# State layer of a decoder step: both prompt tiles in one sequence, running sums by one product of 512 columns

**Trace summary.** How to read it: one execution, slowest core, us unless ns; L and a number is a source line. 1 busy time by engine, 2 the same in 40 slices (tenths; PEclk the granted TensorE clock), 3 DMA queues, 4 the chain that set the end, 5 groups by cost and what they waited for, 6 DMA issues and landing times.

```text
span 1875.4 us, 32458 instructions
## 1 busy us (share of the span) xinstructions
PE 1828.9 (98%) x10990; PEld 1575.2 (84%) x10990; DVE 1477.1 (79%) x1808; ACT 1225.9 (65%) x1600; POOL 199.5 (11%) x233
## 2 busy tenths in 40 slices
PE   7999999999999999999999999999999999999997
PEld 7998899999899777988788888888888888888786
DVE  7698476663698568546898998889988898889898
ACT  6686264433575254335787878878788787887785
POOL 3022120001244411201200000000000000000100
PEclk9999999999999999999999999999999999999999
DMA  7646969654444931785999999999999999999994
GB/s 298 242 146 257 364 241 418 216 169 146 155 157 134 348 111 70 270 312 191 366 391 378 370 347 402 355 384 367 373 380 360 364 377 374 379 364 360 402 384 187
DMA packets 151109, 558.39 MB, mean 298 GB/s; under 512 B 16496, under 2 KB 16496, under 8 KB 149696
## 3 DMA queue, kind: packets, MB, share of 16 engines
q1 hardware_dynamic: 139392, 508.71, 72.7%
q10 hardware_dynamic: 6976, 28.97, 3.8%
q0 software_dynamic: 4608, 19.13, 2.7%
HBM read 520.74 MB, written 36.00 MB: 297 GB/s over the span
## 4 chain that ended last, share of the span: by engine, by line
PE 86%; DVE 7%; ACT 2%; DMA 2%; issue 1%; POOL 1%; SPq 0%; ACTq 0%; DVEq 0%; POOLq 0%
PE ps L2490 10%; PE ps L2494 10%; PE ps L2489 10%; PE ps L1974 10%; PE ps L1975 10%; PE ps L1976 9%; PE ps L2524 6%; PE ps L2528 6%; PE ps L2523 6%; DVE w_lo L1249 1%; PE ps L2502 1%; DVE w_lo L1857 1%; PE ps L2315 1%; DMA raw<-in_experts 1%; PE ps L2115 1%
## 5 line engine op out<-in xcount | busy, mean ns | idle before, releaser
L1857 DVE TENSOR_TENSOR w_lo<-raw,w_hi 128x1024 fp32r<-128x1024 f32 x666 | 786.7, 1222 | 57.4 <-ACT w_hi L1157 54.3
L1157 ACT ACTIVATE w_hi<-raw 128x1024 fp32r<-128x1024 f32 x666 | 702.3, 1061 | 174.1 <-PE ps L2494 66.7
L2489 PE MATMUL ps<-w_hi,xe_hi 128*128 128x512 f32 x896 | 356.7, 398 | 0.5 <-DVE xe_lo L1276 0.5
L2490 PE MATMUL ps<-w_hi,xe_lo 128*128 128x512 f32 x896 | 355.4, 397 | 0.0
L802 ACT ACTIVATE w_hi<-raw 128x1024 fp32r<-128x1024 f32 x212 | 220.0, 1051 | 139.9 <-PE ps L1976 96.0
L1249 DVE TENSOR_TENSOR w_lo<-raw,w_hi 128x1024 fp32r<-128x1024 f32 x212 | 267.2, 1271 | 54.6 <-ACT w_hi L802 54.2
L2494 PE MATMUL ps<-w_lo,xe_hi 128*128 128x512 f32 x896 | 281.6, 395 | 0.0
L1974 PE MATMUL ps<-h_hi,w_hi 128*128 128x288 f32 x928 | 276.8, 298 | 3.7 <-DVE w_lo L1249 2.6
L1975 PE MATMUL ps<-h_lo,w_hi 128*128 128x288 f32 x928 | 275.0, 296 | 0.0
L1976 PE MATMUL ps<-h_hi,w_lo 128*128 128x288 f32 x928 | 274.9, 296 | 0.0
L2494 PEld LDWEIGHTS ps<-w_lo,xe_hi 128*128 128x128 f32 x896 | 168.2, 188 | 40.9
(11 more groups left out here) (453 smaller groups left out, 2533.0 us busy)
## 6 DMA issues: line engine op xcount, KB each, us to landing
raw<-in_experts SPq DMA_DIRECT2D x672, 512.0 KB, 5.5
raw<-in_stream SPq DMA_DIRECT2D x253, 512.0 KB, 4.7
rest<-in_stream SPq DMA_DIRECT2D x28, 512.0 KB, 7.7
x_rows<-zeros ACTq DMA_DIRECT2D x1, 13824.0 KB, 60.0
out_ssd_s<-s_new ACTq DMA_DIRECT2D x16, 512.0 KB, 6.5
home<-in_stream SPq DMA_DIRECT2D x8, 512.0 KB, 7.2
xs<-x_rows POOLq DMA_DIRECT2D x8, 512.0 KB, 5.0
y_rows<-ye POOLq DMA_DIRECT2D x8, 512.0 KB, 7.3
```

What stands on the lines that cost most here:

```text
L1157: act.activation(w_hi[:, (NSPLIT + p) % HL, :], raw[:, slot, :], ACT.Copy) \
L1857: dve.tensor_tensor(w_lo[:, (NSPLIT + p) % HL, :], raw[:, (NRING + p) % RAW, :], w_hi[:, (NSPLIT + p) % HL, :].bitcast(F32), ALU.subtract) \
L2489: pe.matmul(out, xe_hi[:, ka * P:(ka + 1) * P], w_hi[:, k, w], start=ka == 0, stop=False)
L2490: pe.matmul(out, xe_lo[:, ka * P:(ka + 1) * P], w_hi[:, k, w], start=False, stop=False)
```

**Starting point.**

| | before |
|---|---|
| median of 3 runs | 1880.83 us (1880.43 to 1887.21) |
| profiled execution, its own time | 1877.05 us |
| span of the profiled execution | 1875.4 us |
| PE busy | 1828.9 us (98%) |
| DVE busy | 1477.1 us (79%) |
| ACT busy | 1225.9 us (65%) |
| POOL busy | 199.5 us (11%) |
| chain that ended last | PE 86%, DVE 7%, ACT 2%, DMA 2% |

**Computes.**

```python
A_cs = jnp.cumsum(A, axis=-1)
L = jnp.exp(segsum(A))
CB = jnp.einsum('bclgn,bcsgn->bcgls', Cm, Bm)
y_diag = jnp.einsum('bcgls,bgecls,bcsgep->bclgep', CB, L, X)
decay_states = jnp.exp(A_cs[..., -1:] - A_cs)
states = jnp.einsum('bclgn,bgecl,bclgep->bcgepn', Bm, decay_states, X)
...
y_off = jnp.einsum('bclgn,bcgepn,bgecl->bclgep', Cm, states, jnp.exp(A_cs))
y = (y_diag + y_off).reshape(b, nc * Q, g, e, p)[:, :T]
...
y = y * jax.nn.silu(z.astype(jnp.float32))
yg = y.reshape(B, T, SSD_GROUPS, D_INNER // SSD_GROUPS)
yg = yg * lax.rsqrt(jnp.mean(yg * yg, axis=-1, keepdims=True) + EPS)
y = (yg.reshape(B, T, D_INNER) * norm_g.astype(jnp.float32)).astype(h.dtype)
return y @ w_out, s_new, conv_new
```

**Modification.** Both prompt tiles become one sequence of 16 head blocks. The transposes of tile 1, its C.B product and the carried state of tile 0 stand between the blocks of tile 0 (`BETWEEN`). The running sums `acs` are turned once by two products, multiplied by a 0/1 pattern and split in two halves that lie in the upper and lower 64 rows of one tile, so that one product of 128 rows and 512 columns gives the sums of four heads; the mask is added by one product of 512 columns. `eb` and `ce` have two buffers. The squares of two groups are summed before the last head blocks; scaling and splitting in front of the output projection go in pieces of 2 or 4 tiles; GpSimd works in quarters of 128x512. The carried state no longer has a buffer `s_b` of its own. `FILL` is zero, so `unread` adds no products in the head blocks; those of the other places stay.

```diff
+BETWEEN = {2: [(("xt", 1, 0), "dve")], 3: [(("xt", 1, 1), "dve")],
+           4: [(("xt", 1, 2), "dve"), (("state", 0, 0), "act")], 5: [(("xt", 1, 3), "dve"), (("state", 0, 1), "act")],
+           6: [(("state", 0, 2), "act")], 7: [(("state", 0, 3), "act"), (("bt", 1), "act"), (("cb", 1), "dve")]}
+
+GN_AT = 16
+
+FILL = (0, 0)
+
+EARLY_SUMS = 2
...
-    for t in range(2):
-        if t:
-            p += [(("xt", t, i), "dve", 0) for i in range(4)]
-        p += [(("bt", t), "act", 0), (("cb", t), "dve", 0)]
-        if t == 0:
-            p += [("y off turn", "dve", 0)]
-        for hb in range(10):
-            if hb < 8:
-                p += [(("ab", t, hb), "act", 0)] + [(("state ab", hb), "act", 0)] * (t == 1)
-            if hb >= 2:
-                p += [(("y", t, hb - 2), "dve", 0)]
-        if t == 0:
-            p += [(("state", t, g), "act", 0) for g in range(GROUPS)]
-    p += [("gn", "act", 0)] + [(("gn all", g), "dve", 0) for g in range(GROUPS)]
+    p += [(("bt", 0), "act", 0), (("cb", 0), "dve", 0), ("y off turn", "dve", 0)]
+    for k in range(18):
+        if k < 16:
+            p += [(("ab", k // 8, k % 8), "act", 0)] + [(("state ab", k % 8), "act", 0)] * (k >= 8)
+        if k == GN_AT:
+            p += [(("gn", 0), None, 0)]
+        if k >= 2:
+            p += [(("y", (k - 2) // 8, (k - 2) % 8), "dve", 0)]
+        p += [(key, eng, 0) for key, eng in BETWEEN.get(k, ())]
+    p += [(("gn", KD - 1), "act", 0)] + [(("gn all", g), "dve", 0) for g in range(GROUPS)]
...
-        tri_r = at("tri_r", [P], F32R, S[9] + 8576)
-        adt_s = [at("adt_hi", [3, HEADS], F32R, dt_off + 1472), at("adt_lo", [3, HEADS], F32R, dt_off + 1856)]
-        eb = at("eb", [512], F32, S[10] + 4096)
-        ce = at("ce", [512], F32, S[10] + 6144)
+        eb = [at(f"eb{i}", [512], F32, (S[10] + 4096, S[2])[i]) for i in range(2)]
+        ce = [at(f"ce{i}", [512], F32, (S[10] + 6144, S[2] + 2048)[i]) for i in range(2)]
+
+        halves = at("halves", [512], F32R, tail)
+        whole = at("whole", [512], F32, tail + 2048)
+        pick = at("pick", [16], F32R, tail + 4096)
+        pick_f = at("pick_f", [32], F32, tail + 4160)
+        own_col = at("own_col", [4], F32, tail + 4288)
...
+        NORMED = [(0, 2), (2, 2), (4, 4), (8, 4), (12, 2), (14, 2)]
...
+            for k in range(16):
+                tt, hb = k // 8, k % 8
+                b = ready(("ab", tt, hb))
+                if k >= 4:
+                    act.wait_ge(full, KEY["y", (k - 4) // 8, (k - 4) % 8] + 1)
+                for j in range(4):
+                    a = act.activation(mt[k % 4][:, j * P:(j + 1) * P], b[:, j * P:(j + 1) * P], ACT.Exp,
+                                       bias=nacs[:, tt, 4 * hb + j:4 * hb + j + 1])
+                a.then_inc(act_freed, 1)
+                if tt == 1:
+                    state_part(hb)
+                    if hb >= 2:
+                        square_tiles(hb - 2)
+                for key, eng in BETWEEN.get(k, ()):
+                    if eng == "act" and key[0] == "state":
+                        g = key[2]
+                        b = ready(key)
+                        if g == 0:
+                            act.wait_ge(state_out[2], 16 * (NB // 2))
+                            act.wait_ge(state_out[3], 16 * (NB // 2))
                         act.activation(s_a[:, g * 512:(g + 1) * 512], b, ACT.Copy).then_inc(act_freed, 1)
+                    elif eng == "act":
+                        turned_b(1)
+            act.activation(unread[:, :], eps[:, 0:1], ACT.Sqrt)
...
-                link(dve.tensor_copy(adt_s[0][:, :, :], adt[:, :, :]))
-                dve.tensor_tensor(adt_s[1][:, :, :], adt[:, :, :], adt_s[0][:, :, :].bitcast(F32), ALU.subtract)
+                dve.tensor_reduce(own_col[:, :], ident.rearrange("p (a j) -> p j a", j=4), AX.X, ALU.add)
+                link(dve.tensor_reduce(pick_f[:, :], ident.rearrange("p (a j) -> p a j", j=4), AX.X, ALU.add))
+                dve.tensor_tensor(pick[:, :], pick_f[:, 0:16], pick_f[:, 16:32], ALU.add)
...
+            def prompt_sums():
+
+                b = ready("acs t", P)
+                link(dve.tensor_tensor(whole[:, :].rearrange("p (j l) -> p j l", j=4),
+                                       b.unsqueeze(1).broadcast_to([P, 4, P]),
+                                       own_col[:, :].unsqueeze(2).broadcast_to([P, 4, P]), ALU.mult))
+                dve.engine_nop().then_inc(dve_freed, 1)
+                link(dve.tensor_copy(halves[:, :], whole[:, :]))
+                dve.tensor_tensor(halves[64:P, :], whole[64:P, :], halves[64:P, :].bitcast(F32), ALU.subtract)                     .then_inc(mask_done, 1)
...
+            def mix(k):
+                tt, hb = k // 8, k % 8
+                g, c0 = hb // 2, TOK[tt][0]
+                act_read(("ab", tt, hb))
+                dve.wait_ge(cbm_done, tt + 1)
+                m = mt[k % 4][:, :].rearrange("p (h l) -> p h l", h=4)
+                dve.tensor_tensor(m, m, cbm[:, g * P:(g + 1) * P].unsqueeze(1).broadcast_to([P, 4, P]),
+                                  ALU.mult).then_inc(mt_done, 1)
+                if tt == 1:
+                    act_read(("state ab", hb))
+                    if hb >= 2:
+                        dve.wait_ge(full, KEY["y", 1, hb - 2] + 1)
+                    dve.tensor_tensor(ce[hb % 2][:, :].rearrange("p (h l) -> p h l", h=4),
+                                      eb[hb % 2][:, :].rearrange("p (h l) -> p h l", h=4),
+                                      bc[:, 4 + g, c0:c0 + P].unsqueeze(1).broadcast_to([P, 4, P]),
+                                      ALU.mult).then_inc(ce_done, 1)
+
+            def outputs(k):
+                tt, hb = k // 8, k % 8
+                c0 = TOK[tt][0]
+                b = ready(("y", tt, hb), 2 * P)
+                for j in range(2):
+                    i = 2 * hb + j
+                    a = dve.scalar_tensor_tensor(y[:, i, c0:c0 + P], y[:, i, c0:c0 + P],
+                                                 par("ssd_d")[:, i:i + 1], b[:, j * P:(j + 1) * P],
+                                                 ALU.mult, ALU.add)
+                a.then_inc(dve_freed, 1)
+                if tt == 1:
+                    dve.wait_ge(dve_freed, FREED[KEY["y", 1, hb]][1])
+                    tiles = slice(2 * hb, 2 * hb + 2)
+                    dve.tensor_tensor(y[:, tiles, :], y[:, tiles, :], zs[:, tiles, :], ALU.mult) \
+                        .then_inc(yz_done, 1)
+
+            for k in range(17):
+                if k < 16:
+                    mix(k)
+                for key, eng in BETWEEN.get(k, ()):
+                    if eng == "dve" and key[0] == "xt":
+                        token_major(1, key[2])
+                    elif eng == "dve":
+                        masked_cb(1)
+                if k:
+                    outputs(k - 1)
+            act_read(("gn", KD - 1))
...
+            scaled_tiles(0)
+            low_tiles(0)
+            low_tiles(1)
+            scaled_tiles(1)
+            low_tiles(2)
+            scaled_tiles(2)
+            low_tiles(3)
+            scaled_tiles(3)
+            low_tiles(4)
+            low_tiles(5)
...
+            def turned_sums():
+                out = open_group("acs t", P)
+                for half in range(2):
+                    a = pe.matmul(out[64 * half:64 * half + 64, :], acs[:, 0:2 * HEADS], ident, start=True, stop=True)
+                close(a)
...
-                def sums(key, hb, mask):
-
-
-                    out = open_group(key, 4 * n, n)
-                    for j in range(4):
-                        for half in range(2):
-                            a = pe.matmul(out[:, j * n:(j + 1) * n],
-                                          adt_s[half][0:n, tt, 4 * hb + j:4 * hb + j + 1].broadcast_to([n, n]),
-                                          tri_r[:, :],
-                                          start=(j == 0 and half == 0), stop=(j == 3 and half == 1 and not mask))
-                    if mask:
-                        for j in range(4):
-                            a = pe.matmul(out[:, j * n:(j + 1) * n], ident_r[:, :], future_r[:, :],
-                                          start=False, stop=(j == 3))
-                    close(a)
...
+            def sums(key, tt, hb, mask):
+
+
+                out = open_group(key)
+                unread(out, FILL[tt] if mask else 0)
+                a = pe.matmul(out, pick[:, 8 * tt + hb:8 * tt + hb + 1].broadcast_to([P, P]), halves[:, :],
+                              start=True, stop=not mask)
+                if mask:
+                    a = pe.matmul(out.rearrange("p (j l) -> p j l", j=4), ident_r[:, :],
+                                  future_r[:, :].unsqueeze(1).broadcast_to([P, 4, P]), start=False, stop=True)
+                close(a)
+
+            def outputs(tt, hb):
+                if hb == 0:
+                    pe.wait_ge(dve_freed, FREED[KEY["xt", tt, 3]][1])
```

(214 more changed lines are left out.)

105 lines of the change are left out of this document (30 added, 75 removed).

**Outcome.** Change in run time: -1.1%.

| | before | after |
|---|---|---|
| median | 1880.94 us (1880.43 to 1887.21, 4 runs) | 1861.7 us (1859.85 to 1864.53, 4 runs) |
| ratio, with its 95% interval | | 0.9891 [0.9874, 0.9908] |
| span of the profiled execution | 1875.4 us | 1858.9 us |
| PE busy | 1828.9 us | 1811.4 us |
| first product with the C.B mask (`mt`) | 666.2 us | 663.8 us |

The time falls by 19.2 us, about 1.1%. The two spans differ by 16.5 us only, since the profiled execution of before took 1877.05 us, 3.9 us under its median, and that of after 1860.53 us, 1.2 us under its own. The lead of 17 us that stands at the output projection is still 16.2 us ahead of the experts and 16.5 us at the end: what the state layer gains is kept.

A forecast was written before the change was run, and what follows sets the result against it. The prediction took TensorE to bound the prompt part of the state layer before and VectorE after. It summed 9.5 + 1.5 - 0.5 = 10.5 us saved, giving 1870.3 us, 8 times in 10 between 1864 and 1881.

The forecast's parts named there:

- The main term: Prompt part of the state layer, 670 to 718 us: relieving TensorE was to save 9.5 us.
- 40 wide products would cost 9 us: Head-block sums on TensorE: 40 products of 512 columns, about 9 us in place of 31 us.
- Order and buffers: Head blocks: carried states and transposes spread over the stretch, ce and eb double-buffered; no size of its own.
- The 20 us that were to leave TensorE: Head-block sums: 31 us of small products become about 9 us of wide ones, so some 20 us go.
- The 48 us become about 38.5: 9.5 us less.: 670 to 718 us: VectorE then bounds with 34.1 us of work plus about 4 us of waits on ScalarE.
- TensorE needs about 24 us: 670 to 718 us: TensorE's 43.6 us of work fall to about 24 us once some 20 us go.
- The 1.5 us behind the stage: Before the output projection: first split not waiting for the second group's scaling, half the group sums early; 1.5 us saved.
- The 0.5 us that the transposed sums were to cost upstream: Ahead of the head blocks: the transposed sums and their split add about 0.5 us.
- The way to slower: TensorE, 60% busy, gets 1.2 GHz; its 24 us become 48, kernel about 1886 us; chance of slower 0.10.

**Why the prediction missed.**

The prediction was 1870.3 us, 10.5 us less than before, in a range from 1864 to 1881; the kernel took 1861.7 us, 19.2 us less, faster than the range allowed. The direction was right, and so was the reason given for it, that TensorE bounds the head blocks. The main term was too small, and TensorE kept less room than forecast.

- **The cause.** The 16 head blocks were bound by TensorE, which made each running sum of four heads with eight products of 128 columns and masked it with four more (twelve products, not the sixteen told of the kernel before): 1.49 us a block. The forecast that 40 wide products would cost 9 us, near 0.23 us each, was right: the sum takes 0.23 us and the mask 0.24 us. Most of the 19.2 us come from these cheap sums together with the new order and its buffers, and little from either alone: the cheap sums by themselves gave 4.2 us, the rest of the change 4.7 us. With the small products put back into the new kernel, and nothing else changed, it took 1876.35 us, so 14.7 us of the 19.2 were lost; with the wide sums put into the old kernel, and its order and single buffers left as they were, it took 1876.78 us, and 15.1 us were missing.
- **Order and buffers.** The prediction had them as a clause, not as a term. Alone, the cheap sums leave the stretch between the tiles (8 us, VectorE 4.1 us busy) and let TensorE fall idle, and its clock drops to half. The 20 us that were to leave TensorE turn into time only if the other engines find their work ready. Which part of the order does it stays open: in the new kernel, single buffers made the blocks 1.0 us longer and bunched boundary work 2.5 us, each taken alone.
- **The step that failed: "The 48 us become about 38.5: 9.5 us less."** It took the floor from VectorE's 34.1 us of work in 670 to 718 us and put 4 us of waits on top. The stage begins at 666.2, so it was 52.0 us with 38.0 us of work in it; it became 37.6 us, 14.4 us less. Only 1.4 us of it are without work on VectorE, not 4, and 36.2 us are counted as work: of VectorE's waits, those on TensorE fell from 10.6 to 0.8 us, and of those on ScalarE nearly all that is left, 2.4 us, comes in front of the first block. The term was sized 4.9 us too small, more than half of the miss of 8.6 us.
- **The step "TensorE needs about 24 us" of the 48.** Too low. TensorE is counted busy for 34.4 us in the new stage, 12.9 us less than the 47.4 of the old one, where some 20 had been forecast; 2.1 us of it are group sums that the change moved in among the blocks, and its first 3.3 us ran at a clock of 0.50. Three more wide products a block, 11 us of TensorE's time, made the kernel 6.7 us longer. In the chain of waits it bounds the first half of the stage and VectorE the second; one more VectorE product a block, 11 us of its time, made the kernel 10.1 us longer. As the chain reads, the stage still ended near VectorE's floor because the two bounds follow each other with little loss between them.
- **The 1.5 us behind the stage.** 0.3 us came (12.3 to 12.0 us). The early group sums gave 1.0 us, and 0.7 us were lost again between the reciprocal and the projection. The first piece of the split is ready at 710.0 us and TensorE at 711.1, but the projection opens two PSUM banks at once, and the second is that of the scaled group which the new order puts behind the split; TensorE starts at 713.4 us.
- **The 0.5 us that the transposed sums were to cost upstream.** Not to be seen. The blocks began 2.4 us earlier than before, but this point moves by itself: in six kernels with the same VectorE and ScalarE instructions up to there (the new one and the five that change it inside the blocks) it lay anywhere from 662.1 to 669.0 us. So neither the cost nor the lead can be put down to the change.
- **What is left of the 19.2 us.** From the first block to the projection the two profiled executions differ by 14.6 us, and the interval of the ratio begins at 17.3 us. At least some 2.7 us therefore lie elsewhere or in how these two executions fell. No run names them; the changed limit on how far weights are split ahead, for one, was not tested alone.
- **The way to slower.** It named a clock of 1.2 GHz in a TensorE that is busy for 60% of the stage. In the new kernel the clock was 0.50 from 664.5 to 667.9 us, right after 3.6 us without a product, in which ScalarE loads its table (1.28 us) and makes the first exponents, and 1.00 in the rest, with TensorE busy for 17.60 of 19.96 us in the second half. In the old kernel with the wide sums alone it was 0.50 in 694 to 698 us and 0.53 in 714 to 718 us, each time after 4 us in which TensorE had been idle for 2.5 and 1.8 us. The Trainium skill, page "TensorE: Matmul & The Clock Gate", Part 1 (The HAM clock gate), says that the slow state is the default and that activity releases it. These falls to 0.50 after idle stretches of TensorE agree.

**What to carry to other kernels.**

Price small products by their number: here, in fp32r, a product of 128 columns took 0.11 us and one of 512 columns 0.23 us, so folding twelve small ones into two wide ones took 1.0 us off each block. The type counts too: the carried state's product, also 512 columns but in plain fp32, took 0.86 us. Then ask at once which engine bounds next and whether its work is ready: the same cheap sums were worth 4.2 us in the old tile order and 14.7 us in one unbroken sequence. When sizing such a stage, begin at its first instruction and end at its last, sum the next engine's work there, and read its present waits one by one: here those on the relieved engine fell from 10.6 to 0.8 us. Before moving work to open a group early, look which buffer or bank that group takes, not only which data it reads.

**What was not expected of the hardware.**

In this case TensorE with cheaper work was slowed by its clock. These are windows of the kernel after at the start of the blocks (length, then busy us and instructions of PE, PEld, DVE, ACT, POOL, then clock, DMA share, GB/s):

```profile
661.00:663.00 2.00, 0.00 (x0) 0.00 (x0) 0.40 (x1) 1.97 (x4) 0.00 (x0) 1.00 0.71 225
663.00:664.60 1.60, 0.00 (x1) 0.03 (x1) 0.84 (x2) 1.60 (x5) 0.00 (x0) 0.97 1.03 417
664.60:666.00 1.40, 1.40 (x10) 1.07 (x11) 1.25 (x2) 1.40 (x7) 0.00 (x0) 0.50 0.75 304
...
668.00:669.00 1.00, 1.00 (x13) 0.81 (x10) 0.74 (x4) 0.80 (x4) 0.00 (x0) 1.00 0.47 193
```

In the kernel before TensorE had its many small sums to do in this place (2.00 of 2.00 us busy from 664 to 666) and kept clock 1.00; here it has nothing for 3.6 us, and the next products run at half speed until 667.9. A wide sum and its mask take 0.43 us each there, and 0.23 and 0.24 us from 669 on. With the small products put back into the new kernel the clock stayed at 1.00 in this place, and TensorE was idle for 1.06 us. With three more wide products a block the clock was 1.00 over the whole of the blocks. Those added products still made the kernel 6.7 us longer.

A short product is far from a quarter of a long one: 0.11 us for 128 columns beside 0.23 us for 512. The Trainium skill, page "TensorE: Matmul & The Clock Gate", Part 1, section "Wait — 56ns, not 53.3ns?", gives 215.7 ns from start to start for 512 columns back to back at 2.4 GHz. The 0.23 us here, each with its own weights, agree nearly. For 128 columns the same sentence gives 55.6 ns; here the measurement, 0.11 us, is twice that and decides.
